# One step of a hybrid decoder layer: eight relays placed behind key chunks, and the samples' retention over eight half tiles

## The edit

- The last value rows' relays for two parts of four groups (eight relays), which ScalarE issued in one row before the first key chunk, are now issued one behind each of key chunks 2 to 9; the loop over chunks begins at 10.
- The samples' retention takes eight half tiles (58 to 65) in place of four (58 to 61): even ones do scores and outputs, odd ones the states. Means, roots and pairs move back by four half tiles, so that the pairs take 76 to 79, the last ones.
- GpSimd's transfers of the new sample states, of the retention gates, and its subtractions for the attention output move by one or two output tiles accordingly.
- TensorE no longer waits for all of the group norm's low parts ahead of the branch projections; it waits for the scaled heads (`gn_x`), does the attention branch's first tile, and waits head by head (`gn_done`) in the retention branch's first tile.

```diff
--- before.py
+++ after.py
@@ -102,7 +102,7 @@
 
 
 N_SLOT = 2 * N_SPILL
-S_RET, S_SMP, S_MEAN, S_ROOT, S_PAIR = 42, 58, 62, 71, 72
+S_RET, S_SMP, S_MEAN, S_ROOT, S_PAIR = 42, 58, 66, 75, 76
 
 
 def kept(f):
@@ -503,23 +503,20 @@
                 if t == 28:
                     pool.wait_ge(S["rt_sf"], 16)
                     pool.dma_start(o["s_pr"], s_prompt[:]).then_inc(S["sp_out"], 16)
-                    new_state(0)
-                    new_state(1)
-                if t == 29:
-                    new_state(2)
-                    new_state(3)
-                if t == 31:
+                if 29 <= t < 33:
+                    new_state(t - 29)
+                if t == 33:
                     pool.wait_ge(S["s0_out"], 64)
                     for u in range(2):
                         pool.wait_ge(S[f"spill{u}"], 16 * 4)
                     gates(0)
                     gates(1)
-                if 31 <= t < 35:
-                    oa_low(2 * (t - 31))
-                    oa_low(2 * (t - 31) + 1)
-                if t in (35, 36):
-                    pool.wait_ge(S["gn_x"], 2 * (t - 34))
-                    gates(t - 33)
+                if 33 <= t < 37:
+                    oa_low(2 * (t - 33))
+                    oa_low(2 * (t - 33) + 1)
+                if t in (37, 38):
+                    pool.wait_ge(S["gn_x"], 2 * (t - 36))
+                    gates(t - 35)
 
             for u in range(2):
                 pool.wait_ge(S[f"spill{u}"], 16 * (N_SPILL // 2))
@@ -815,9 +812,9 @@
                 n = item(s, S_RET, 16)
                 if n is not None:
                     retained(n)
-                t = item(s, S_SMP, 4)
-                if t is not None:
-                    retained_s(t)
+                e = item(s, S_SMP, 8)
+                if e is not None and e % 2 == 0:
+                    retained_s(e // 2)
                 p = item(s, S_PAIR, HR // 2)
                 if p is not None:
                     for h in (2 * p, 2 * p + 1):
@@ -881,10 +878,6 @@
                 if k == 11:
                     split(B_U + 1)
                     relay(NG - 1, 5)
-            for n in range(N_FEAT, NG):
-                for j in (0, 1):
-                    relay(n, j)
-
             def gelu_out(t, loops=()):
                 if t >= 2:
 
@@ -899,9 +892,12 @@
 
             plain(0)
             plain(1)
-            with act.Fori(0, UA // 2 - 2) as i:
+            for c in range(8):
+                plain(2 + c)
+                relay(N_FEAT + c // 2, c % 2)
+            with act.Fori(0, UA // 2 - 6) as i:
                 for u in range(2):
-                    plain(2 + u, [i])
+                    plain(10 + u, [i])
 
             for tt in range(TT):
                 act.wait_ge(S["ft_x"], tt + 1)
@@ -1286,10 +1282,12 @@
                                     mkd[0:64, h].unsqueeze(2).broadcast_to([64, NB_S, DKR]), ALU.mult
                                     ).then_inc(S["st_kb"], 1)
 
-            def state_s(t):
+            def output_s(t):
                 dve.wait_ge(S["ro_c"], 16 + t + 1)
                 dst = o_r[:, 2 * t:2 * t + 2, NP_TOK:T]
                 v.tensor_tensor(dst, dst, PS[:, 2:4, P:P + 64], ALU.add).then_inc(S["st_of"], 1)
+
+            def state_s(t):
                 for q in range(2):
                     dve.wait_ge(S["st_s"], 2 * t + q + 1)
                     st = s0[t][:, 4 * q:4 * q + 4]
@@ -1384,8 +1382,8 @@
                     b_out(s - 34)
                 if n is not None:
                     state(n)
-                if t is not None:
-                    state_s(t)
+                if e is not None:
+                    (state_s if e % 2 else output_s)(e // 2)
                 p = item(s, S_PAIR, HR // 2)
                 if p is not None:
                     scaled(p)
@@ -2067,6 +2065,8 @@
                     ins = mm(PS[:, 2, 64 * u:64 * u + 64], vr_tok[0:64, 4, 2 * t + u], att[0:64, t % 2, u, 0:64],
                              start=True, stop=True)
                 ins.then_inc(S["st_o"], 1)
+
+            def s_states(t):
                 pe.wait_ge(S["st_kb"], 2 * t + 2)
                 for q in range(2):
                     for u in range(2):
@@ -2112,12 +2112,12 @@
                     a_scores(s)
                 elif s < 32 + NB_S:
                     b_scores(s - 32)
-                n, e = item(s, S_RET, 16), item(s, S_SMP, 4)
+                n, e = item(s, S_RET, 16), item(s, S_SMP, 8)
                 h, p = item(s, S_MEAN, HR + 1), item(s, S_PAIR, HR // 2)
                 if n is not None:
                     r_scores(n)
-                if e is not None:
-                    s_scores(e)
+                if e is not None and e % 2 == 0:
+                    s_scores(e // 2)
                 if h is not None and h < HR:
                     means(h)
                 if p is not None:
@@ -2146,7 +2146,7 @@
                 if n is not None:
                     r_out(n)
                 if e is not None:
-                    s_out(e)
+                    (s_states if e % 2 else s_out)(e // 2)
                 if h:
                     variances(h - 1)
 
@@ -2154,13 +2154,19 @@
                      s % 2 == 1, at=4).then_inc(s_used, 1)
 
             pe.wait_ge(S["oab"], 8)
-            pe.wait_ge(S["gn_done"], HR)
+            pe.wait_ge(S["gn_x"], HR)
             for m in range(2):
                 for r, (xh, xl) in enumerate(((oa_hi, oa_lo), (or_hi, or_lo))):
                     b = B_BR + 2 * m + r
                     pe.wait_ge(s_free_a, A_BR + 2 * m + r - 1)
                     pe.wait_ge(s_lo, b + 1)
-                    tile(ring_a(r), None, (r, 0, 8), xh, xl, range(8), True, True).then_inc(s_used, 1)
+                    if m == 0 and r == 1:
+                        for h in range(HR):
+                            pe.wait_ge(S["gn_done"], h + 1)
+                            ins = tile(ring_a(r), None, (r, 0, 8), xh, xl, [h], h == 0, h == HR - 1, at=h)
+                    else:
+                        ins = tile(ring_a(r), None, (r, 0, 8), xh, xl, range(8), True, True)
+                    ins.then_inc(s_used, 1)
             with pe.Fori(2, KD) as m:
                 for r, (xh, xl) in enumerate(((oa_hi, oa_lo), (or_hi, or_lo))):
                     pe.wait_ge(s_free_a, m * 2 + (A_BR + r - 1))
```

## The program it belongs to

```python
h = rms_norm(x)
q_a, k_a, v_a, q_r, k_r, v_r, g_r, gate_a, gate_r = split(h @ w_in)
br_a = sink_window_attention(q_a, k_a, v_a) @ w_br_a

# retention, 8 heads of 64 x 128, state s per head (for the samples it comes from the cache)
att = einsum('bihd,bjhd->bhij', q_r, k_r) * intra
o = einsum('bhij,bjhv->bihv', att, v_r) + einsum('bihd,bhdv->bihv', q_r, s) * cross   # outputs
s = s * cdec + einsum('bjhd,bjhv->bhdv', k_r * kdec, v_r)                             # states
o = (o - mean(o)) * rsqrt(var(o) + EPS) * ln_ret                                      # per head
br_r = (o * silu(g_r)) @ w_br_r

x = x + (sigmoid(gate_a) * br_a + sigmoid(gate_r) * br_r) @ w_o
h2 = rms_norm(x)
x = x + peer(h2)      # queries @ sub-keys, top 16, gelu(h2 . u[expert]) * gate, @ v[expert]
x = x + sigmoid(rms_norm(x) @ w_ple_gate) * (p @ w_ple_proj)
```

## The kernel as it stood

| | |
|---|---|
| time, median of 3 runs | 4874.76 us (4861.51 to 4878.88) |
| the profiled execution | 4876.89 us, span 4875.3 us |
| TensorE (PE) matmul busy | 4806.0 us, 99% |
| TensorE weight load (PEld) busy | 4725.5 us, 97% |
| VectorE (DVE) busy | 2692.6 us, 55% |
| ScalarE (ACT) busy | 1246.7 us, 26% |
| GpSimd (POOL) busy | 1234.8 us, 25% |
| mean granted TensorE clock | 0.989 of full speed |

### Profiler output for the unedited kernel

How to read it: one execution, slowest core, us unless ns; L and a number is a source line. 1 busy time by engine, 2 the same in 40 slices (tenths; PEclk the granted TensorE clock), 3 DMA queues, 4 the chain that set the end, 5 groups by cost and what they waited for, 6 DMA issues and landing times.

```text
span 4875.3 us, 85059 instructions
## 1 busy us (share of the span) xinstructions
PE 4806.0 (99%) x33385; PEld 4725.5 (97%) x33385; DVE 2692.6 (55%) x5056; ACT 1246.7 (26%) x1633; POOL 1234.8 (25%) x896
## 2 busy tenths in 40 slices
PE   8999999999999999999999999999999999999997
PEld 8999999989999999999999999999999999999997
DVE  6644442234326799266666400000699999999844
ACT  4113332133222122211111122222222222222332
POOL 1000000010000024333333344444433333433310
PEclk9999999899999999999999999999999999999999
DMA  6553355445534443355555543334788888888522
GB/s 207 165 166 103 124 155 165 137 148 172 193 121 138 145 139 106 104 173 168 172 174 182 172 146 109 106 105 133 289 309 307 311 305 315 307 305 314 177 79 90
DMA packets 505927, 882.43 MB, mean 181 GB/s; under 512 B 34064, under 2 KB 365856, under 8 KB 483488
## 3 DMA queue, kind: packets, MB, share of 16 engines
q1 hardware_dynamic: 184128, 468.24, 28.9%
q0 software_dynamic: 51328, 278.08, 15.2%
q10 hardware_dynamic: 270336, 134.25, 9.8%
HBM read 796.17 MB, written 220.46 MB: 209 GB/s over the span
## 4 chain that ended last, share of the span: by engine, by line
PE 95%; DVE 3%; issue 1%; DMA 1%; ACT 1%; ACTq 0%; POOL 0%; another core or an unknown queue 0%; DVEq 0%; POOLq 0%; SPq 0%
PE PS L1823 66%; PE PS L2295 23%; PE PS L2268 1%; DVE w_lo L1034 0%; PE PS L1931 0%; PE PS L1957 0%; PE PS L2212 0%; PE PS L2074 0%; DMA w_raw<-in_w 0%; ACT w_hi L635 0%; PE PS L2064 0%; DVE h_lo L1058 0%; ACTq L670 0%; PE PS L1945 0%; DVE ss L1064 0%
## 5 line engine op out<-in xcount | busy, mean ns | idle before, releaser
L1823 PE MATMUL PS<-h_hi,w_hi 128*128 128x288 f32 x7808 | 1700.3, 299 | 29.8 <-DVE h_lo L1058 13.0
L1823 PE MATMUL PS<-h_hi,w_lo 128*128 128x288 f32 x7808 | 1679.6, 297 | 0.0
L1823 PE MATMUL PS<-h_lo,w_hi 128*128 128x288 f32 x7808 | 1679.4, 297 | 0.0
L1823 PEld LDWEIGHTS PS<-h_hi,w_hi 128*128 128x128 f32 x7808 | 1262.1, 190 | 61.2 <-issue 45.3
L1823 PEld LDWEIGHTS PS<-h_lo,w_hi 128*128 128x128 f32 x7808 | 1266.1, 190 | 0.0
L1823 PEld LDWEIGHTS PS<-h_hi,w_lo 128*128 128x128 f32 x7808 | 1265.6, 190 | 0.0
L635 ACT ACTIVATE w_hi<-w_raw 128x1024 fp32r<-128x1024 f32 x522 | 554.5, 1063 | 2456.4 <-PE PS L1823 2424.5
L544 POOL TENSOR_TENSOR w_lo<-w_raw,w_hi 128x1024 fp32r<-128x1024 f32 x254 | 620.7, 2444 | 1434.8 <-ACT w_hi L635 1434.8
L1034 DVE TENSOR_TENSOR w_lo<-w_raw,w_hi 128x1024 fp32r<-128x1024 f32 x270 | 333.8, 1237 | 517.9 <-ACT w_hi L635 514.2
L1651 DVE TENSOR_TENSOR af<-gl,g_in 128x416 f32<-128x416 f32 x128 | 77.4, 605 | 553.8 <-DMA g_in<-gate_scr 553.8
L2295 PE MATMUL PS<-a_hi,w_hi 128*128 128x416 f32 x1024 | 362.0, 354 | 3.8 <-DVE a_lo L1659 3.8
(11 more groups left out here) (310 smaller groups left out, 5030.8 us busy)
## 6 DMA issues: line engine op xcount, KB each, us to landing
w_raw<-in_w SPq DMA_DIRECT2D x652, 512.0 KB, 4.0
v_rows<-in_w ACTq DMA_DIRECT2D x512, 256.0 KB, 3.8
v_raw<-in_w SPq DMA_DIRECT2D x128, 512.0 KB
act_scr<-gsp POOLq DMA_DIRECT2D x128, 288.0 KB, 3.7
gate_scr<-g_st POOLq DMA_DIRECT2D x13, 2048.0 KB, 9.0
gl<-act_scr SPq DMA_DIRECT2D x32, 832.0 KB
g_in<-gate_scr SPq DMA_DIRECT2D x32, 832.0 KB
spill_scr<-spill POOLq DMA_DIRECT2D x40, 288.0 KB, 4.8
```

Source lines behind the costliest of these rows:

```text
L1823: ins = mm(dst[:, a], w[:, m, at + n], xx[:, k, a * TH:(a + 1) * TH], start=first and n == 0 and r == 0, stop=last and n == len(ks) - 1 an ...
```

## Measured

Change in run time: -0.34%.

The changed kernel took 4857.37 us (median of 20 runs, 4851.12 to 4866.4) against 4874.99 us for the kernel before (20 runs, 4861.51 to 4882.95): 17.6 us less. The ratio is 0.9966, with a 95% interval of 0.9960 to 0.9972. The profiled executions have spans of 4875.3 and 4854.5 us, 20.8 us apart.

A forecast was written before the change was run, and what follows sets the result against it. TensorE, busy 99% of the span, sets the end, so only its idle time and lower-clock time can be won. 4874.8 - 10.7 (relays) - 7 (samples) + 1 (shifted pairs) = 4858 us; range 4847 to 4872 us.

The forecast's parts named there:

- The relays: Ahead of the first key chunks: spreading ScalarE's eight relays wins back 8.2 us of waiting and 2.5 us of lower clock, 10.7 us.
- The samples: Samples' retention: eight half tiles for four win back about half of up to 15.6 us of lost full clock, 7 us.
- the argument by halves: Samples' retention: eight half tiles halve the thin work in each, but not its sum; so about half back, 7 us.
- The end: Group norm's pairs end right at the branch projections; the other branch's product comes first and should cover that; 1 us added.
- The sum: Whole kernel: 4874.8 - 10.7 - 7 + 1 = 4858 us, 0.34% less.

## Looking back

### Why the prediction was right in its total, and where a term was not

The main cause of the 17.6 us is a wait that ended: ScalarE issued 16 transfers in a row (14.76 us) ahead of the split of the next weights, and TensorE ran dry for 8.2 us and then worked at a lower clock; with a relay behind each of eight chunks the stretch of the key chunks (from the last sub-key product to the transposes behind the chunks' first part) takes 281.9 us in place of 292.7, 10.8 us less. Most of the rest is TensorE's clock in the samples' retention: the eight half tiles there take 85.25 us, where four with the samples and four plain ones took 90.8.

- The relays. The prediction took 10.7 us: 8.2 us of waiting and 2.5 us of lower clock behind it, by instruction counts. The stretch shows 10.8 us. With the row put back ahead of the chunks and all else as changed, TensorE waits 8.2 us again. That it is the row and not the place is shown by the changed kernel with the same row behind chunk 9: TensorE waits 6.6 us there, with a clock of 0.51 and 0.80 behind, and the stretch grows by 8.6 us again. The weights themselves were not late: they had landed at least 6 us before the split began.
- The samples. The prediction took 7 us, half of what the low clock costs, since the thin work in each half tile is halved. In the profiled executions of before and after it was 5.6 us; with four half tiles again and everything else as changed the eight half tiles took 92.4 us in place of 85.25, which is 7.1 us. Over all profiles with this work, three with the samples in four half tiles (90.8, 92.4 and 93.9 us with the plain ones) and four with them in eight (83.7 to 85.3 us), the means lie 7.5 us apart. So the size holds, and it varies by some microseconds from one execution to the next. By the granted clock, an estimate: some 15 us of full clock were lost before (65.4 us at a mean of 0.77) and some 8.5 us after (85.25 us at 0.90).
- What the argument by halves did not tell is where the rest is lost. The half tiles with the states run at full pace (2.50 us for 32 products); each half tile with the outputs loses the clock behind them (7.8 to 8.9 us for 48 large matmuls that take 6.4). In the one profile with the outputs cut in two within the half tile, two of four kept the full clock and the other two lost more, and the median of its runs, 2.3 us lower, lies within the spread. So half the thin work in each half tile, half the loss, came out at the right size without a shown reason, and that is in part luck.
- The end. The prediction charged 1 us because the pairs of the group norm now end right at the branch projections. This term missed: the stretch from the first product of the pairs to the first product that waits for the branch gates got 1.0 us shorter, not longer (55.98 us against 56.95, four plain half tiles taken out). TensorE shows no wait for the last heads, so the attention branch's first tile did cover them; it waits 0.7 us for the first gates, 0.5 us before. The gain is not shown to be the change's: the first product of the pairs alone, behind a wait of 2.9 us in both, took 4.20 us before and 2.89 after (2.13 us in the later pairs of both), and the rest of the stretch 0.3 us more than before. Why that product ran faster is open.
- The sum, 4858 us, lies 0.6 us from 4857.37. The missed term and the samples' 5.6 in place of 7 us nearly cancel: 10.8 + 5.6 + 1.0 = 17.4 us against 10.7 + 7 - 1 = 16.7. So close a hit is luck: the interval of the measured gain is 13.6 to 19.5 us, and work ahead of the change alone differed by 5.6 us between the two profiles.

### What to carry to other kernels

A row of transfers costs the engine that issues it, in its program order, even when no one waits for the data (16 issues took 14.76 us of ScalarE here): count the issues by their rows in the trace, and put them a few at a time behind work that the next stage needs, where the issuing engine idles. Where an engine is busy 99% of the span, look at its granted clock by windows: the half tiles with small matmuls lost some 15 us of full clock here (65.4 us at a mean of 0.77), more than the visible wait of 8.2 us. Lay two traces side by side by the starts of the same instructions, since stretches that a change does not touch can differ by several microseconds between executions (5.6 us here).

### What the runs showed of the hardware

- Issues on ScalarE's queue, 256 KB each, took 0.64 us each in twos and 0.92 us on average in a row of 16 (14.76 us); in the row of 16 behind chunk 9 it was 0.96 us (15.4 us).
- Behind the gap of 8.2 us the granted clock was 0.50, the lower of the two levels, 1.2 GHz in place of 2.4. The Trainium skill, "TensorE: Matmul & The Clock Gate", section "HAM oscillation — how this bites in real kernels", says that gaps in which TensorE idles bring the throttled clock. The trace agrees at both places where the row of relays stood, with 0.50 behind 8.2 us and 0.51 behind 6.6 us. In the samples' half tiles the clock fell as well, to a mean of 0.77 over 65.4 us, and there the trace shows TensorE busy throughout and no wait: it fell beside small matmuls, without an idle gap.
- The fall is not the same in each execution. The samples' four half tiles, with the same instructions, took 65.2, 66.9 and 68.4 us in three profiles, at a mean granted clock of 0.77, 0.74 and 0.73.
